# Score blocks and PV matmuls of the previous head group issued alternately in windowed attention

## The chip, the cores and the metric

One Trainium2 chip, all 8 cores. Each core runs the same program on one of the 8 samples of the batch; the cores exchange nothing. The metric is device time in microseconds of the slowest core. Engines are called PE (TensorE), DVE (VectorE), ACT (ScalarE), POOL (GpSimd) and SP (SyncE, which here only issues DMAs).

## What is computed

Two trunk layers over 4096 latent tokens of width 1024, with 256 context tokens. Layer 0 mixes tokens (spatial gating and a Fourier transform) and is not touched. Layer 1, which holds the change, is windowed grouped-query attention: 16 query heads of width 64 in 4 groups, each group of 4 heads sharing one key and value head. Queries are taken in blocks of 128 tokens.

```python
qb = lax.dynamic_slice_in_dim(qg, start, Q_BLOCK, axis=1)
s_win = jnp.einsum('bqkgd,bjkd->bkgqj', qb, kb).astype(jnp.float32) * scale
s_win = jnp.where(valid, s_win, NEG_INF)          # |qpos - kpos| <= 128
s_ctx = jnp.einsum('bqkgd,bjkd->bkgqj', qb, k_ctx).astype(jnp.float32) * scale
p = sink_softmax(jnp.concatenate([s_ctx, s_win], axis=-1), sink_b)
vals = jnp.concatenate([v_ctx, vb], axis=1)
return jnp.einsum('bkgqj,bjkd->bqkgd', p.astype(v.dtype), vals)
...
y = (o * jax.nn.silu(g)) @ w_out_c[i]
```

## The kernel before

Layer 0 writes its result to a scratch tensor in HBM; layer 1 reads it back tile by tile. A tile is 128 tokens, and there are 32 of them. Everything in layer 1 is issued in program order by one host loop; a small planner turns reads and writes of buffers into semaphore waits, and each engine executes its own instructions strictly in the order in which they were issued. The order of issue is written out by hand: two generators per tile, `stageA(t)` and `stageB(n)`, are advanced one step (to the next `yield`) at a time by the letters of `order` (L1282). In step t of the loop, letter `A` advances stage A of tile t, `l`, `a` and `n` stage A of tile t+1, `b` stage B of tile t-2 and `o` stage B of tile t-3.

Stage A (L1117): load of x; sum of squares, power on POOL and scaling (L1127); transposes into hT; five input projections of 8 matmuls of 128x512 each (two for q, one for k and v, two for the gate), into two PSUM banks in turn; rotary encoding of q and k (`rope`, L1085: three products on DVE from PSUM, then an add on POOL); gate by tanh on ACT and one DVE instruction (L1154); transposes of q and k.

Stage B (L1170), for a tile n: its key blocks are `blocks`: two of context (no mask), then the window's block n-1 (mask 0), n (no mask) and n+1 (mask 1). So an inner tile has five blocks, with masks on the third and on the fifth; tiles 0 and 31 have four. For each of the four head groups `kh`:

- `QK(kh)` (L1184): for each block one matmul of 128x512 into one of three PSUM banks (`pSt`: two called pZ and one called pS in the trace), an exp on ACT that reads the bank and writes a tile `PT` in bf16, and, for the masked blocks, a product with the mask, in turn on DVE and POOL. In an inner tile the third block's mask is therefore always on DVE, and the fifth's always on POOL.
- `PV(kh)` (L1205): for each of the 4 heads of the group (`hl`) and each block one matmul of 128x65 into the single accumulator `pO` (p_pA in the trace): 20 matmuls in an inner tile, then on DVE the denominator (L1220), its reciprocal (L1223) and a 128x256 product from PSUM, and on POOL the product with the gate into `o_` (L1227).

Then come the transposes of `o_` (oT), the output projection (16 matmuls) with the residual added on DVE, and, a step later, the final norm and the store.

The groups are staggered by one: QK(0), QK(1), PV(0), QK(2), PV(1), QK(3), PV(2), PV(3), with a `yield` behind each. With `order`, the sequence in one step of the loop is: QK(0); projection q0; QK(1), PV(0); projection q1; QK(2), PV(1); projection kv; QK(3), PV(2); projection g0; PV(3); projection g1; normalisation of the next tile; oT transposes; q and k transposes; hT transposes of the next tile; output projection. All matmuls are issued in `mm` (L328), all elementwise products of two tensors in `tt` (L344), all exps in `act` (L341), transposes in `tr` (L331).

Of the kernel before, what the change touches and what calls it, by code (L numbers as in the profile page):

```python
# [8 lines left out]
AF = mybir.ActivationFunctionType  # L9
ALU = mybir.AluOpType  # L10
# [285 lines left out]
class Builder:  # L296
# [695 lines left out]
    def layer1(self, d_x1, d_ctx1, d_out, ar):  # L992
        b = self
# [14 lines left out]
        maskb = b.sbt("maskb", [128, 256], BF16)  # L1008
# [4 lines left out]
        kTd = b.sbt("kTd", [128, 4, NR, 128], BF16)  # L1013
        Vp = b.sbt("Vp", [128, NR, 4, 65], BF16)
        kcT = b.sbt("kcT", [128, 4, 2, 128], BF16)
        Vc = b.sbt("Vc", [128, 2, 4, 65], BF16)
# [12 lines left out]
        pSt = [pZ[2], pZ[3], pS]  # L1029
# [45 lines left out]
        PT = [ar.alloc("PT%d" % i, [128, 512], BF16) for i in range(12)]  # L1075
# [94 lines left out]
        def stageB(n):  # L1170
            x_ = xs.pop(n)
            qTn = qT[n % 3]
            s_ = sg[n % 3]
            o_ = og[n % 2]
            blocks = [("c", 0, None), ("c", 1, None)]
            if n > 0:
                blocks.append(("w", (n - 1) % NR, 0))
            blocks.append(("w", n % NR, None))
            if n < NT - 1:
                blocks.append(("w", (n + 1) % NR, 1))  # L1180
            rounds = [blocks[i:i + 2] for i in range(0, len(blocks), 2)]
            ptss = {}

            def QK(kh):  # L1184
                pts = {}
                rt = 64 * (kh // 2)
                c4 = 4 * (kh % 2)
                for (kind, idx, mk) in blocks:
                    ps_ = self.next("pSt", pSt)
                    pt = self.next("PT", PT)  # L1190
                    if kind == "c":
                        lhs = kcT[:, kh, idx, :]
                        lb = kcT.b
                    else:
                        lhs = kTd[:, kh, idx, :]
                        lb = kTd.b
                    b.mm(ps_[:], lhs, qTn[:, c4:c4 + 4, :], True, True, [lb, qTn.b], [ps_.b])
                    b.act(pt[:], ps_[:], AF.Exp, [ps_.b], [pt.b], scale=0.125)
                    if mk is not None:
                        b.tt(b.pick("mask_eng", ["dve", "pool"]), pt.ap(0, 128, 0, [[128, 4], [1, 128]]), pt.ap(0, 128, 0, [[128, 4], [1, 128]]),  # L1200
                             maskb.ap(0, 128, mk * 128, [[0, 4], [1, 128]]), ALU.mult, [pt.b, maskb.b], [pt.b])
                    pts[(kind, idx)] = pt
                ptss[kh] = pts

            def PV(kh):  # L1205
                pts = ptss[kh]
                po = pO[0]
                for hl in range(4):
                    for bi2, (kind, idx, mk) in enumerate(blocks):
                        pt = pts[(kind, idx)]  # L1210
                        if kind == "c":
                            rhs = Vc[:, idx, kh, :]
                            rb = Vc.b
                        else:
                            rhs = Vp[:, idx, kh, :]
                            rb = Vp.b
                        b.mm(po[:, hl * 65:(hl + 1) * 65], pt[:, hl * 128:(hl + 1) * 128], rhs,
                             bi2 == 0, bi2 == len(blocks) - 1, [pt.b, rb], [po.b])
                dn = den[kh % 2]
                p.add("dve", lambda e, dn=dn, po=po, kh=kh: e.scalar_tensor_tensor(  # L1220
                    out=dn[:, 0:4], in0=po.ap(0, 128, 64, [[65, 4]]), scalar=2.0, in1=esink[:, 4 * kh:4 * kh + 4],
                    op0=ALU.mult, op1=ALU.add), [po.b, esink.b], [dn.b])
                p.add("dve", lambda e, dn=dn: e.reciprocal(out=dn[:, 4:8], in_=dn[:, 0:4]), [dn.b], [dn.b])  # L1223
                ot = on_t[kh % 2]
                b.tt("dve", ot.ap(0, 128, 0, [[64, 4], [1, 64]]), po.ap(0, 128, 0, [[65, 4], [1, 64]]),
                     dn.ap(0, 128, 4, [[1, 4], [0, 64]]), ALU.mult, [po.b, dn.b], [ot.b])
                b.tt("pool", o_[:, kh * 256:(kh + 1) * 256], ot[:], s_[:, kh * 256:(kh + 1) * 256], ALU.mult, [ot.b, s_.b], [o_.b])  # L1227

            QK(0)
            yield  # L1230
            QK(1)
            yield
            PV(0)
            yield
            QK(2)
            yield
            PV(1)
            yield
            QK(3)
            yield  # L1240
            PV(2)
            yield
            PV(3)
            yield
            oT = ogT[n % 2]
            pX = self.next("pXr", self.pXs)
            for c in range(8):
                b.tr(pX[:, c * 128:(c + 1) * 128], o_[:, c * 128:(c + 1) * 128], self.identB[:], [o_.b, self.identB.b], [pX.b])
            b.cp("act", oT.ap(0, 128, 0, [[1, 1024]]), pX[:], [pX.b], [oT.b])
            yield  # L1250
            for cb in range(2):
                pz = self.next("pzin", pZ[0:2])
                for k in range(8):
                    b.mm(pz[:], oT[:, k, :], wo1[:, k, cb * 512:(cb + 1) * 512], k == 0, k == 7, [oT.b, wo1.b], [pz.b])
                b.tt("dve", x_[:, cb * 512:(cb + 1) * 512], pz[:], x_[:, cb * 512:(cb + 1) * 512], ALU.add, [pz.b, x_.b], [x_.b])
            yield
            s2 = ss2[n % 2]
            b.sumsq(x_, s2)
            b.rstd_from_ss(s2)
            p.add("dve", lambda e: e.scalar_tensor_tensor(out=x_[:], in0=x_[:], scalar=s2[:, 3:4], in1=fg[:],  # L1260
                                                          op0=ALU.mult, op1=ALU.mult), [x_.b, s2.b, fg.b], [x_.b])
            p.dma("sp", d_out.ap()[n * 128:(n + 1) * 128, :], x_[:], reads=[x_.b])
            yield
# [12 lines left out]
        def stepB(n):  # L1276
            if 0 <= n < nb_run:
                if n not in gB:
                    gB[n] = stageB(n)
                next(gB[n], None)  # L1280
# [115 lines left out]
```

How the kernel before makes its waits and increments, by code:

```python
            def body(e):  # L127
# [11 lines left out]
                            need[key] = val  # L139
                    if op.is_dma and op.pre_dma_wait > 0:
                        key = ("d", ename, op.dma_slot)
                        if need.get(key, 0) < op.pre_dma_wait:
                            need[key] = op.pre_dma_wait
                    for key, val in need.items():
                        if waited.get(key, 0) >= val:
                            continue
                        waited[key] = val
                        sem = esem[key[1]] if key[0] == "e" else dsem[key[1]][key[2]]
                        e.wait_ge(sem, val)
                        stats[ename][1] += 1
                    inst = op.fn(e)
                    stats[ename][0] += 1
                    if op.is_dma:
                        inst.then_inc(dsem[ename][op.dma_slot], 16)
                    elif op.signal:
                        inst.then_inc(esem[ename], 1)
                if ename in dsem:
                    nd = self.dma_count[ename]
                    for s in range(len(dsem[ename])):
                        cnt = (nd - 1 - s) // self.N_DMA_SEMS + 1 if nd > s else 0
                        if cnt > 0 and waited.get(("d", ename, s), 0) < 16 * cnt:
                            e.wait_ge(dsem[ename][s], 16 * cnt)
```

## Time and profile before

| | |
|---|---|
| median of 3 runs | 2234.87 us (2233.01 to 2234.95) |
| profiled execution | 2229.83 us; span of its slowest core 2228.3 us |
| spans of the 8 cores | 2214.5 to 2228.3 us |
| mean granted PE clock of the cores | 0.868 to 0.873 of full |
| attention loop (layer 1, 32 tiles) | from about 1280 us to the end |
| busy shares of the span | PE 68%, DVE 48%, ACT 30%, POOL 26% |

The profile is of one execution, on its slowest core. PE's busy time has modelled ends: a 128x512 matmul is shown as 0.38 us long though the next one starts 0.216 us after it, so a short wait can be covered by the tail of the matmul before. Idle time stands in brackets behind the instruction that it precedes, with what released it. Some matmul records are missing, so counts of matmuls in a row can be short by a few.

### The profile page before, as it was taken

Reading aid. Unit: us, or ns where it says so; the run is one execution under the profiler, and the core shown is the slowest. Engines: PE = TensorE matmul, PEld = TensorE weight load, DVE = VectorE, ACT = ScalarE, POOL = GpSimd, SP = SyncE. Lnnn points to the kernel's source line nnn. Section 1 sums busy time; section 2 is a strip of 40 time slices with the busy share of each in tenths; the row PEclk is TensorE's granted clock in tenths of the full one; section 3 lists DMA queues with packets and bytes.
Section 4 is the critical chain, followed back from the end, with each engine's and each line's share of the span. In section 5 each row is a group of like instructions: output and inputs, shape, how many; then the busy total and the mean of one; then the engine's idle time right before and its main releaser. Section 6 shows DMA issues by size and latency. Waiting matters only on the chain.

```text
span 2228.3 us, 33003 instructions; the slowest of 8 cores (2214.5 to 2228.3 us)
## 1 busy us (share of the span) xinstructions
PE 1509.2 (68%) x10838; PEld 806.7 (36%) x10992; DVE 1066.6 (48%) x1741; ACT 659.7 (30%) x1111; POOL 589.0 (26%) x752
## 2 busy tenths in 40 slices
PE   5403566655298888888630578877777887777785
PEld 4301222544144444443520243333444443434442
DVE  0103355455344444443112456666666666666663
ACT  0110233445111111111010144444444444444443
POOL 0031121000222222222002234443344444434442
PEclk9656788766599999999875799999999999999998
DMA  6562332000423332331766001111100111110000
GB/s 193 159 182 76 119 118 86 1 1 17 145 86 113 112 107 108 111 113 67 224 210 210 10 1 39 39 39 39 39 30 29 39 39 39 39 39 34 26 30 39
DMA packets 67995, 175.18 MB, mean 79 GB/s; under 512 B 5490, under 2 KB 34034, under 8 KB 67316
## 3 DMA queue, kind: packets, MB, share of 16 engines
q1 hardware_dynamic: 51892, 145.80, 19.4%
q10 hardware_dynamic: 15936, 27.27, 4.0%
q8 instruction: 91, 1.49, 0.3%
q14 instruction: 76, 0.62, 0.1%
HBM read 138.44 MB, written 34.60 MB: 78 GB/s over the span
## 4 chain that ended last, share of the span: by engine, by line
PE 54%; DVE 11%; DMA 11%; issue 10%; ACT 9%; POOL 4%; DVEq 0%; ACTq 0%; SPq 0%; POOLq 0%
PE p_pZ L328 38%; ACT main L341 6%; PE p_pA L328 5%; PE p_pS L328 4%; DMA main<-ada_w 3%; PE p_pB L328 3%; DVE main L344 3%; PE p_pX L331 3%; ACT main L354 2%; DVE main L356 2%; DVE s_junk L478 2%; DVE s_xn L1127 2%; DMA main<-w_in_c 2%; POOL main L344 2%; DMA main<-w_in_ab 2%
## 5 line engine op out<-in xcount | busy, mean ns | idle before, releaser
L328 PE MATMUL p_pZ<-main 128*128 128x512 bf16 (+5 forms) x4755 | 1050.3, 373 | 199.0 <-DMA main<-ada_w 50.9
L328 PEld LDWEIGHTS p_pZ<-main 128*128 128x128 bf16 (+4 forms) x4894 | 476.8, 119 | 664.2 <-issue 354.1
L344 POOL TENSOR_TENSOR main<-main 128x512 bf16<-128x512 bf16 (+4 forms) x434 | 474.3, 1102 | 899.9 <-ACT main L341 342.9
L341 ACT ACTIVATE main<-p_pZ 128x512 bf16<-128x512 f32 (+1 forms) x506 | 286.4, 607 | 519.6 <-PE p_pZ L328 314.2
L344 DVE TENSOR_TENSOR main<-p_pZ,main 128x512 f32<-128x512 f32 (+2 forms) x480 | 247.2, 532 | 337.2 <-PE p_pZ L328 302.1
L331 PE MATMUL p_pX<-s_identB,s_xn 128*128 128x128 bf16 x648 | 57.0, 239 | 235.0 <-DVE s_xn L348 105.0
L328 PE MATMUL p_pS<-main 128*128 128x512 bf16 (+5 forms) x688 | 153.9, 316 | 39.5 <-ACT main L341 18.7
L344 DVE TENSOR_TENSOR main<-main 128x512 bf16<-128x512 bf16 (+2 forms) x133 | 127.5, 959 | 99.5 <-ACT main L341 71.2
L328 PE MATMUL p_pA<-main 128*128 128x65 bf16 (+1 forms) x2775 | 160.7, 210 | 4.1 <-DVE main L344 2.6
L354 ACT CAST main<-p_pZ 128x512 bf16<-128x512 f32 (+1 forms) x122 | 85.2, 716 | 245.3 <-PE p_pZ L328 172.0
L341 ACT ACTIVATE main<-p_pS 128x512 bf16<-128x512 f32 x210 | 127.9, 609 | 100.5 <-PE p_pS L328 100.4
L331 PEld LDWEIGHTS p_pX<-s_identB,s_xn 128*128 128x128 bf16 x648 | 46.0, 107 | 255.7 <-issue 248.9
L328 PEld LDWEIGHTS p_pA<-main 128*128 128x128 bf16 x2784 | 119.6, 97 | 46.9 <-issue 4.6
L356 DVE CAST main<-p_pZ 128x512 bf16<-128x512 f32 (+1 forms) x61 | 60.9, 1022 | 99.5 <-ACT main L354 43.8
L328 PE MATMUL p_pB<-main 128*128 128x512 bf16 (+3 forms) x460 | 83.0, 344 | 34.8 <-ACT main L341 22.2
L328 PEld LDWEIGHTS p_pS<-main 128*128 128x128 bf16 (+3 forms) x690 | 60.9, 115 | 116.4 <-issue 77.7
L344 DVE TENSOR_TENSOR main<-p_pX,main 128x1024 bf16<-128x1024 bf16 x81 | 98.4, 1215 | 6.2 <-PE p_pX L331 5.8
L344 DVE TENSOR_TENSOR main<-p_pA,main 128x256 f32<-128x256 f32 (+2 forms) x161 | 86.0, 534 | 25.5 <-DVE main L1223 11.6
L478 DVE SCALAR_TENSOR_TENSOR s_junk<-main 128x1024 bf16<-128x1024 f32 x68 | 82.8, 1218 | 6.3 <-DMA main<-ctx_scratch 5.7
L1154 DVE SCALAR_TENSOR_TENSOR main<-main,p_pZ 128x512 f32<-128x512 f32 x64 | 44.0, 688 | 70.9 <-PE p_pA L328 34.7
L354 ACT COPY main<-p_pX 128x1024 bf16<-128x1024 bf16 (+1 forms) x76 | 62.6, 823 | 46.7 <-PE p_pX L331 46.5
L331 PE MATMUL p_pX<-s_identB,main 128*64 128x128 bf16 (+1 forms) x788 | 53.1, 235 | 33.6 <-DVE main L344 28.8
(72 smaller groups left out, 836.9 us busy)
## 6 DMA issues: line engine op xcount, KB each, us to landing
main<-x SPq DMA_DIRECT2D x96, 512.0 KB, 4.0
x_scratch<-main SPq DMA_DIRECT2D x32, 512.0 KB, 2.6
main<-x_scratch SPq DMA_DIRECT2D x32, 512.0 KB, 3.2
out<-main SPq DMA_DIRECT2D x32, 512.0 KB, 2.6
main<-ada_w SPq DMA_DIRECT2D x12, 1024.0 KB, 8.4
main<-ada_w ACTq DMA_DIRECT2D x12, 1024.0 KB, 7.4
main<-w_out_ab SPq DMA_DIRECT2D x12, 512.0 KB, 3.9
main<-w_in_ab ACTq DMA_DIRECT2D x8, 640.0 KB, 4.2
```

The source lines that it names most:

```text
L328: self.p.add("pe", lambda e: e.matmul(out=out, lhsT=lhsT, rhs=rhs, start=start, stop=stop), reads, writes)
L331: self.p.add("pe", lambda e: e.transpose(out=out, in_=in_, identity=ident), reads, writes)
L341: self.p.add("act", lambda e: e.activation(out=out, in_=in_, func=func, **kw), reads, writes)
L344: self.p.add(eng, lambda e: e.tensor_tensor(out=out, in0=in0, in1=in1, op=op), reads, writes)
L354: self.p.add("act", lambda e: e.copy(out=out, in_=in_), reads, writes)
L356: self.p.add(eng, lambda e: e.tensor_copy(out=out, in_=in_), reads, writes)
L478: self.p.add("dve", lambda e: e.scalar_tensor_tensor(out=self.junk[:], in0=x_[:], scalar=1.0, in1=x_[:], op0=ALU.mult, op1=ALU.mult, accum ...
L1127: self.p.add("dve", lambda e: e.scalar_tensor_tensor(out=n_[:], in0=x_[:], scalar=s0[:, 3:4], in1=Arow1[:], op0=ALU.mult, op1=ALU.mult), [ ...
L1154: p.add("dve", lambda e, s_=s_, pz=pz, gb=gb: e.scalar_tensor_tensor(out=s_[:, gb * 512:(gb + 1) * 512], in0=s_[:, gb * 512:(gb + 1) * 512 ...
```

## The change

In stage B, `QK` and `PV` are split. `q(kh, i)` issues one block of QK (matmul, exp, mask); it returns at once where a tile has fewer blocks. `pv(kh, hl)` issues the matmuls of one head of PV, and behind the fourth head also the denominator, reciprocal and the two products. Group 0's QK is issued as before. Then, for each kh from 1 to 3, blocks of QK(kh) and heads of PV(kh-1) are issued alternately in two parts with a `yield` behind each, and the fifth block of QK(kh) is issued after the fourth head of PV(kh-1), with the instructions that belong to it. PV(3) is alone as before. The number of `yield`s is unchanged.

```diff
-            def QK(kh):
-                pts = {}
...
-                for (kind, idx, mk) in blocks:
...
+            def q(kh, i):
+                if i >= nb:
+                    return
+                kind, idx, mk = blocks[i]
...
+                b.mm(ps_[:], lhs, qTn[:, c4:c4 + 4, :], True, True, [lb, qTn.b], [ps_.b])
+                b.act(pt[:], ps_[:], AF.Exp, [ps_.b], [pt.b], scale=0.125)
+                if mk is not None:
+                    b.tt(b.pick("mask_eng", ["dve", "pool"]), pt.ap(0, 128, 0, [[128, 4], [1, 128]]),
+                         pt.ap(0, 128, 0, [[128, 4], [1, 128]]), maskb.ap(0, 128, mk * 128, [[0, 4], [1, 128]]),
+                         ALU.mult, [pt.b, maskb.b], [pt.b])
+                ptss.setdefault(kh, {})[(kind, idx)] = pt
+
+            def pv(kh, hl):
...
+                    b.mm(po[:, hl * 65:(hl + 1) * 65], pt[:, hl * 128:(hl + 1) * 128], rhs,
+                         bi2 == 0, bi2 == nb - 1, [pt.b, rb], [po.b])
+                if hl < 3:
+                    return
...
-            QK(0)
+            for i in range(5):
+                q(0, i)
             yield
-            QK(1)
-            yield
-            PV(0)
...
-            PV(3)
+            for kh in range(1, 4):
+                q(kh, 0)
+                pv(kh - 1, 0)
+                q(kh, 1)
+                pv(kh - 1, 1)
+                yield
+                q(kh, 2)
+                pv(kh - 1, 2)
+                q(kh, 3)
+                pv(kh - 1, 3)
+                q(kh, 4)
+                yield
+            for hl in range(4):
+                pv(3, hl)
             yield
```

## Rows read from the trace of the kernel before

**Rows 1.** The page: busy us (share of the span) and instructions of each engine.

```profile
PE 1509.2 (68%) x10838; PEld 806.7 (36%) x10992; DVE 1066.6 (48%) x1741; ACT 659.7 (30%) x1111; POOL 589.0 (26%) x752
```

**Rows 2.** Stages: length, busy PE, PEld, DVE, ACT, POOL, clock, DMA share, GB/s.

```profile
1500.00:1600.00 100.00, 79.87 (x657) 40.84 (x667) 64.85 (x129) 47.02 (x88) 43.79 (x53) 0.97 0.09 33
```

**Rows 3.** PE's waits, 1500 to 2100 us: total us, times, longest.

```profile
PE p_pX L331 <- DVE s_xn L1127: 41.8, 20, 2.4
PE p_pZ L328 <- ACT main L341: 25.2, 54, 0.7
PE p_pB L331 <- POOL main L344: 23.1, 20, 1.4
PE p_pS L328 <- ACT main L341: 12.5, 27, 0.5
```

**Rows 4.** Timeline of PE, QK(1), PV(0), projection q1: start us, us, instruction.

```profile
1614.15 0.38 PE L328 MATMUL p_pS<-main 128*128 128x512 bf16 x1
...
1615.42 0.38 PE L328 MATMUL p_pS<-main 128*128 128x512 bf16 x1 [0.46 <-ACT main L341]
1615.91 0.38 PE L328 MATMUL p_pZ<-main 128*128 128x512 bf16 x1
1616.13 0.77 PE L328 MATMUL p_pA<-main 128*128 128x65 bf16 x20
1616.95 1.89 PE L328 MATMUL p_pZ<-main 128*128 128x512 bf16 x8
1618.67 0.38 PE L328 MATMUL p_pS<-main 128*128 128x512 bf16 x1
```

**Rows 5.** Timeline of ACT: first exps of QK(0), of QK(1).

```profile
1610.98 1.08 ACT L341 ACTIVATE main<-p_pZ 128x512 bf16<-128x512 f32 x2 [7.88 <-PE p_pZ L328]
...
1614.68 0.60 ACT L341 ACTIVATE main<-p_pS 128x512 bf16<-128x512 f32 x1 [1.15 <-PE p_pS L328]
```

**Rows 6.** Timeline of DVE: mask(0,2), rope q0, mask(1,2), 128x256 product, mask(2,2).

```profile
1612.66 0.43 DVE L344 TENSOR_TENSOR main<-main 128x512 bf16<-128x512 bf16 x1 [1.18 <-ACT main L341]
1614.42 1.55 DVE L344 TENSOR_TENSOR main<-p_pZ,main 128x512 f32<-128x512 f32 x3 [1.34 <-PE p_pZ L328]
1616.36 1.37 DVE L344 TENSOR_TENSOR main<-main 128x512 bf16<-128x512 bf16 x1 [0.39 <-ACT main L341]
...
1618.19 0.42 DVE L344 TENSOR_TENSOR main<-p_pA,main 128x256 f32<-128x256 f32 x1
...
1620.67 1.37 DVE L344 TENSOR_TENSOR main<-main 128x512 bf16<-128x512 bf16 x1 [0.39 <-ACT main L341]
```

**Rows 7.** Timeline of POOL: mask(0,4); rope's add; mask(2,4); mask(3,4) with product(2).

```profile
1613.68 1.15 POOL L344 TENSOR_TENSOR main<-main 128x512 bf16<-128x512 bf16 x1 [6.88 <-ACT main L341]
...
1616.18 1.27 POOL L344 TENSOR_TENSOR main<-main 128x512 bf16<-128x512 f32 x1 [1.35 <-DVE main L344]
...
1621.72 1.33 POOL L344 TENSOR_TENSOR main<-main 128x512 bf16<-128x512 bf16 x1
...
1626.00 1.83 POOL L344 TENSOR_TENSOR main<-main 128x512 bf16<-128x512 bf16 x2 [0.48 <-ACT main L341]
```

**Rows 8.** Timeline of PE: last projection of the step, oT transposes.

```profile
1627.78 1.89 PE L328 MATMUL p_pZ<-main 128*128 128x512 bf16 x8
1631.10 0.61 PE L331 MATMUL p_pB<-s_identB,main 128*128 128x128 bf16 x8 [1.43 <-POOL main L344]
```

**Rows 9.** Tile 30, no projections left: POOL's masks, and PV(3) on PE.

```profile
2178.22 1.15 POOL L344 TENSOR_TENSOR main<-main 128x512 bf16<-128x512 bf16 x1 [6.10 <-ACT main L341]
...
2185.83 1.83 POOL L344 TENSOR_TENSOR main<-main 128x512 bf16<-128x512 bf16 x2 [0.75 <-ACT main L341]
...
2187.12 0.65 PE L328 MATMUL p_pA<-main 128*128 128x65 bf16 x16 [0.16 <-POOL main L344]
```

**Rows 10.** Two steps of the loop, each between two scalings (L1127); columns as Rows 2.

```profile
1544.43:1573.01 28.58, 22.47 (x189) 11.65 (x192) 19.33 (x38) 13.74 (x26) 12.49 (x15) 1.00 0.10 38
1573.01:1603.33 30.32, 24.04 (x189) 12.25 (x192) 19.47 (x38) 13.70 (x25) 12.49 (x15) 0.94 0.09 35
```

More of the change, by code:

```diff
@@ L1182, in stageB @@
             ptss = {}
-            def QK(kh):
-                pts = {}
-                rt = 64 * (kh // 2)
-                c4 = 4 * (kh % 2)
-                for (kind, idx, mk) in blocks:
[L1189 to L1203, printed above, removed]
@@ L1205, in PV @@
-            def PV(kh):
+            nb = len(blocks)
+            def q(kh, i):
+                if i >= nb:
+                    return
+                kind, idx, mk = blocks[i]
+                c4 = 4 * (kh % 2)
+                ps_ = self.next("pSt", pSt)
+                pt = self.next("PT", PT)
+                if kind == "c":
+                    lhs, lb = kcT[:, kh, idx, :], kcT.b
+                else:
+                    lhs, lb = kTd[:, kh, idx, :], kTd.b
+                b.mm(ps_[:], lhs, qTn[:, c4:c4 + 4, :], True, True, [lb, qTn.b], [ps_.b])
[5 more added lines that the diff above has]
+                ptss.setdefault(kh, {})[(kind, idx)] = pt
@@ L1206, in PV @@
+            def pv(kh, hl):
                 pts = ptss[kh]
                 po = pO[0]
[L1208 to L1218, printed above, removed]
+                for bi2, (kind, idx, mk) in enumerate(blocks):
+                    pt = pts[(kind, idx)]
+                    if kind == "c":
+                        rhs, rb = Vc[:, idx, kh, :], Vc.b
+                    else:
+                        rhs, rb = Vp[:, idx, kh, :], Vp.b
+                    b.mm(po[:, hl * 65:(hl + 1) * 65], pt[:, hl * 128:(hl + 1) * 128], rhs,
+                         bi2 == 0, bi2 == nb - 1, [pt.b, rb], [po.b])
+                if hl < 3:
+                    return
@@ L1227, in PV @@
                 b.tt("pool", o_[:, kh * 256:(kh + 1) * 256], ot[:], s_[:, kh * 256:(kh + 1) * 256], ALU.mult, [ot.b, s_.b], [o_.b])
-            QK(0)
+            for i in range(5):
+                q(0, i)
             yield
-            QK(1)
-            yield
-            PV(0)
[L1234 to L1242, printed above, removed]
-            PV(3)
+            for kh in range(1, 4):
[12 more added lines that the diff above has]
+                pv(3, hl)
             yield
```

## The prediction

> **What bounds the kernel now.** I read the page first. TensorE (PE) is busy 68% of the span [rows 1]; a 100 us window in the middle of the attention loop shows PE 79.9, DVE 64.9, ACT 47.0, POOL 43.8 us busy [rows 2]. No engine is full, so the order of waits decides. The waits of PE over 600 us, 20 steps of the loop, name four causes: x normalised for the next tile (41.8 us), exps that free a score bank (25.2 + 12.5), POOL's last product before the oT transposes (23.1) [rows 3]. Nowhere among them is a wait of PV for a mask: PV's operands are always ready. That is what the change can spoil.
>
> All times below are relative to T = 1610.45, the start of QK of head group 0 in one step (its first exp starts at 1610.98 [rows 5], and an exp starts 0.53 after its matmul: 1614.15 to 1614.68 [rows 4, 5]). One QK of five blocks takes 1614.15 to 1616.13 = 1.98 us, where five matmuls at the spacing of 0.216 (eight in 1.72) would take 1.08: with three banks the fourth matmul waits for the first exp (1615.42) and the fifth for the second (1615.91) [rows 4]. PV then takes 0.82, an input projection 1.72; a loop segment (QK, PV, projection) is 4.52 us [rows 4]. The gap that the change aims at is thus 0.90 us per QK, though the wait row shows only 0.46 of it, the modelled matmul tail being counted busy.
>
> **The change, part by part.** No instruction is added or removed: 20 score matmuls, 20 exps, 80 PV matmuls, masks, divisions and products stay, and no DMA and no queue of SP is touched. The number of yields is the same, so projections and transposes keep their places between the steps.
>
> (a) PE order. QK(k) and PV(k-1) were one after the other; now each fifth of PV sits behind a score matmul. If all operands were ready: score matmuls at 0, 0.42, 0.84, 1.27 (first exp frees its bank: 1.27 = 1615.42 - 1614.15) and 1.76, PV quarters of 0.205 between them, end 1.98. That is 1.98 for 2.80: 0.82 us saved for each of three segments, 2.46 us a step. QK(0) and PV(3) stay alone.
>
> (b) When PV(0) first needs its mask. POOL's mask of block 4 of QK(0) ends at 1613.68 + 1.15, T + 4.38 [rows 7]. Every PV quarter contracts over all five blocks, so its fifth matmul needs that mask. Before, PV(0) started at T + 5.68, after. Now PV(0) reaches it at T + 3.70 + 0.216 + 0.16 = 4.08 and waits to 4.52 (POOL's end to PE 0.14: 2186.98 to 2187.12 [rows 9]). So 0.4 of the gain is lost.
>
> (c) POOL's queue changes order, and this decides. The product `ot * s_` and the division before it are issued with the last PV quarter, and `q(kh, 4)`, whose mask goes to POOL, comes after it. Before, POOL ran mask(k,4), then product(k-1); now product(k-1), then mask(k,4). DVE's order (mask(k,2), then the division chain of PV(k-1)) is as it was, and ACT's too. But PV(k)'s first quarter now needs mask(k,4), which stands behind product(k-1), which needs all of PV(k-1), which needed mask(k-1,4). A ring closes through PE, ACT, DVE and POOL. Behind the waiting matmul the whole PE queue stands: the other quarters, three score matmuls, the projection.
>
> One turn of the ring, from the end M of mask(k-1,4): PE resumes at 0.14; q(k,1) at 0.18, q(k,2) two slots of 0.42 later at 0.60; its exp at 1.20 (behind the exp before, spacing 0.49); DVE's mask 0.70 after the start of that exp (1616.36 - 1615.66, the third exp of that QK by this spacing) at 1.90, 0.43 long if POOL is idle [rows 6]. PV(k-1) is done by then. Division chain, from the mask's end to the end of the 128x256 product on DVE: 1617.73 to 1618.61, 0.9, so 3.23. POOL follows a DVE result after 0.21 (1615.97 to 1616.18): 3.44; product 0.70 (1.83 for the pair less 1.15 [rows 7]); mask 1.15: 5.29. A turn takes 5.3 us against the segment of 4.52.
>
> The first turn is longer. The exp of q(1,2) starts at 5.58, DVE's mask at 6.28, while POOL adds rope's halves from 5.73 to 7.00. Such a mask took 1.37 and ended 0.28 after POOL's add (1617.45, 1617.73) [rows 6, 7]: here at 7.3. Chain 8.2, product 8.4 to 9.1, mask to 10.26. So M1 = 10.26 where it was 8.33 (1617.45 + 1.33), M2 = 15.55, M3 = 20.84. PE's work between two of them (1.66 + 1.72 + 0.42 us) ends before the mask does, so nothing of PE's order pays. PV(3) resumes at 20.98; the last projection starts 0.6 later at 21.6. Before, it started at 1627.78 [rows 8], T + 17.3. **Each step loses 4.25 us.**
>
> I took 1.15 for POOL's mask. Rows show 1.15 and 1.33 [rows 7]; the longer one ran while DVE's own mask (1620.67 + 1.37) ended [rows 6], which in the new order lies before it. With 1.33 each time the step would lose 4.8.
> The Trainium skill, page SBUF — State Buffer, section Who interferes with whom, says that a DVE instruction with two SBUF inputs and a GpSimd instruction that reads SBUF exclude each other, but one with a single SBUF input does not contend. By that rule rope (one input from PSUM) leaves POOL's mask at the short value; without it the long value is as good, and the forecast would be 16 us higher. No row of before shows this mask beside rope alone.
>
> (d) Is any of it given back at the step's end? PE idles 1.43 us before the oT transposes, for the last product on POOL, and 2.1 before the hT transposes, for the normalised tile (41.8 over 20) [rows 3, 8]. PV(3) now ends just before the last projection, so the first idle shrinks to some 0.4. But the second is tied to the end of that projection (tanh on ACT, gate on DVE, sum of squares, POOL's power, scaling), and moves along with it: nothing comes back through it. If the chain were bound by oT instead, the loss would be 4.25 - 1.0 = 3.2. That and a ring with every price at its lowest (5.1 a turn, no contention in the first) give 3.2 to 3.3; a ring of 5.7 and a first turn of 6.2 give 5.2.
>
> (e) Ends of the loop. Steps 1 to 29 have the ring. Step 0 has its only mask in block 3, before the last quarter, and step 31 in block 2; there no order flips, and QK plus PV of four blocks is 1.65 for 1.69, nothing. Step 30 has no projections: its M0 is 1.15 after 2178.22, three turns of 5.3 put M3 at 2195.3, and PV(3) passes its mask at 2195.4 instead of 2187.12 [rows 9]: 8.3 us lost. (PV(3) there waits 0.16 for POOL, where no projection lies between: the mechanism, at work already.)
>
> **The sum.** 29 x 4.25 + 8.3 = 131.5 us. The profiled execution spans 2228.3 us on its slowest core and took 2229.8, 5.0 below the median 2234.87; I add to the median: 2366.
>
> **The rivals.**
> Loop bound by the ring, as above: 2366, own range 2335 (3.2 a step) to 2394 (5.2). For it: it follows from program order alone. Against: only that prices come from one step.
> Rival one, the clock also falls in the new waits (2 us each, three a step). Of two steps in a row (from one scaling of the next tile to the next) one has the full granted clock, 2.4 GHz, throughout and lasts 28.58 us, the other has 0.94 on average, a stretch of it at 1.2 GHz, and lasts 30.32 [rows 10], so a dip costs 1.7 where PE bounds. Inside the ring PE has slack, and only the 0.42 ahead of q(k,2) doubles: 0.4 a turn, 1.2 a step, 35 us: 2401. Before such a stretch PE has idled and done transposes only, while the new waits lie between dense matmuls, which speaks against this rival.
> The Trainium skill, page TensorE: Matmul & The Clock Gate, section A second HAM failure mode: psum-queue depth-cycling, says that short idles between groups of matmuls can make the clock oscillate. By it this rival would be the rule.
> Rival two, the other side: faster. If mask(k,4) were ready when PV(k) asks, (a) and (b) hold: 2.46 - 0.42 = 2.0 a step, 59 us, 2176. The place is POOL between product(k-1) and mask(k,4); it decides for faster once a turn falls below 4.5 - 0.8 = 3.7 us. The turn holds 1.85 us of POOL and 1.3 of DVE work alone, plus exps, so I see no way down to it.
> Rival three, the interleave changes nothing because POOL keeps pace with the old segment: a turn of 4.5, first one 5: 0 to 5 us, about 2237.
>
> **Chances.** Ring 0.80, clock as well 0.10, faster 0.06, no change 0.02, slower by little 0.02. About 0.2% is what a measurement of this kernel can tell from no change. So faster 0.06, same 0.02, slower 0.92. The range from 2325 to 2408 takes in the ring's own range and the clock's value.
>
> **What would show it.** PE's waits in the loop should name POOL for PV (`p_pA`), about 1.6 to 2.1 us three times a step and 0.4 in the first; the exp waits should shrink, since score matmuls are now apart. POOL should show the 128x256 product ahead of the 128x512 mask. M1, M2, M3 should be 5.3 apart, DVE's masks mostly 0.43. The step should be 4.25 longer, 32.8 without and 34.6 with a clock dip, with PE's busy share near 0.70. Wrong if no PV wait for POOL appears, if oT's wait stays at 1.4, if the granted clock in the loop is below 0.93, or if the loss sits in step 30 only.

## The result and the profile after

The changed kernel takes 2384.23 us (median), the kernel before 2234.91 in the same comparisons: ratio 1.0672, 95% interval 1.0653 to 1.0692, so 6.7% slower, or 149 us. Some executions of any kernel here run in a slower state, and the ratios compare only those that do not. Its profiled execution took 2378.45 us; the spans of the cores are 2359.9 to 2376.9 us, and all eight cores are longer.

Busy us (share of the span) and instructions of each engine, to be held against [rows 1]:

```profile
PE 1558.1 (66%) x10838; PEld 836.8 (35%) x10992; DVE 1019.5 (43%) x1741; ACT 670.9 (28%) x1111; POOL 576.9 (24%) x752
```

The instruction counts are the same. DVE and POOL are busy for less time; PE is busy 49 us more and ACT 11, but the share of PE falls from 68% to 66%. Most of the lost time lies in waits. PE's waits over 700 us, again 20 steps of the loop (total us, times, longest):

```profile
PE p_pA L328 <- POOL main L344: 89.7, 77, 1.7
PE p_pX L331 <- DVE s_xn L1127: 54.5, 20, 3.1
PE p_pB L331 <- POOL main L344: 10.4, 20, 0.8
...
PE p_pZ L328 <- ACT main L341: 7.0, 15, 0.5
PE p_pA L328 <- DVE main L344: 4.1, 20, 0.6
PE p_pS L328 <- ACT main L341: 2.8, 6, 0.5
```

Against [rows 3]: the waits for an exp went from 37.7 us to 9.8, as the interleave is meant to do. In their place stands a wait that was not there, PV (`p_pA`) for POOL, 89.7 us, four times a step. The wait for the last product before oT fell from 23.1 to 10.4, and that for the normalised tile rose from 41.8 to 54.5.

Where it happens, in one ordinary step, on PE's timeline (start us, us, instruction, idle before it and what ended it). T is 1730.15 here, 3.23 us ahead of POOL's mask(0,4) as in [rows 7]:

```profile
1734.07 0.29 PE L328 MATMUL p_pA<-main 128*128 128x65 bf16 x4
1734.68 0.19 PE L328 MATMUL p_pA<-main 128*128 128x65 bf16 x1 [0.32 <-POOL main L344]
...
1738.45 0.32 PE L328 MATMUL p_pA<-main 128*128 128x65 bf16 x4 [0.15 <-DVE main L344]
1740.43 0.19 PE L328 MATMUL p_pA<-main 128*128 128x65 bf16 x1 [1.66 <-POOL main L344]
...
1744.45 0.22 PE L328 MATMUL p_pA<-main 128*128 128x65 bf16 x2 [0.34 <-ACT main L354]
1745.67 0.19 PE L328 MATMUL p_pA<-main 128*128 128x65 bf16 x1 [1.00 <-POOL main L344]
...
1748.93 0.40 PE L328 MATMUL p_pA<-main 128*128 128x65 bf16 x4
1750.97 0.65 PE L328 MATMUL p_pA<-main 128*128 128x65 bf16 x16 [1.64 <-POOL main L344]
1751.46 1.89 PE L328 MATMUL p_pZ<-main 128*128 128x512 bf16 x8
1753.85 0.61 PE L331 MATMUL p_pB<-s_identB,main 128*128 128x128 bf16 x8 [0.51 <-POOL main L344]
```

In each group the first four matmuls of the first PV quarter run (in the third group with 0.34 us for ACT between them), then the fifth stands until POOL's mask is there: 0.32, 1.66, 1.00 and 1.64 us. The last projection starts at T + 21.31. POOL in the same step:

```profile
1733.38 1.15 POOL L344 TENSOR_TENSOR main<-main 128x512 bf16<-128x512 bf16 x1 [6.88 <-ACT main L341]
...
1738.45 3.06 POOL L344 TENSOR_TENSOR main<-main 128x256 bf16<-128x256 f32 x3 [1.31 <-DVE main L344]
1743.69 1.83 POOL L344 TENSOR_TENSOR main<-main 128x256 bf16<-128x256 f32 x2 [2.18 <-DVE main L344]
...
1748.99 1.83 POOL L344 TENSOR_TENSOR main<-main 128x256 bf16<-128x256 f32 x2 [2.57 <-DVE main L344]
```

The pieces that begin at 1738.45, 1743.69 and 1748.99 are product(k-1) first (out<-in 128x256), then the mask. In [rows 7] the mask came first. POOL idles 1.3 to 2.6 us ahead of each pair, until DVE's product is there, and PE then idles while POOL works the pair off (from 1738.77 to 1740.43 in the first). Each engine waits for the other in turn: the ring.

Two steps of the loop, from one scaling of the next tile to the next (columns as in [rows 2]):

```profile
1723.03:1757.26 34.23, 24.55 (x189) 12.54 (x192) 17.76 (x38) 13.94 (x25) 12.06 (x15) 0.95 0.08 31
...
1653.13:1688.67 35.54, 25.73 (x189) 13.07 (x192) 17.81 (x38) 13.94 (x25) 12.08 (x15) 0.90 0.08 31
```

A step lasts 34.2 to 35.5 us where [rows 10] show 28.58 and 30.32. Over 28 steps of each trace the mean is 34.58 against 29.94. No step of the changed kernel keeps the full clock. Of the 28, 16 have one slow stretch at 1.2 GHz of some 4 us (granted clock 0.95) and 12 have twice as much (0.90); before, 22 had one and 6 had none. Read in windows of 0.5 us, the 12 are of two kinds. In 4 it is one stretch of 7.5 us, next to the scaling, where the single ones lie too. In the other 8 a second stretch begins inside the ring, 17.5 to 18.6 us behind the scaling. In each of these 8 it begins within about 1 us of the end of PV(1)'s wait of 1.66 us for POOL, as here:

```profile
1601.50 0.19 PE L328 MATMUL p_pA<-main 128*128 128x65 bf16 x1 [1.66 <-POOL main L344]
...
1602.80 3.70 PE L328 MATMUL p_pZ<-main 128*128 128x512 bf16 x9
...
1612.55 0.65 PE L328 MATMUL p_pA<-main 128*128 128x65 bf16 x16 [1.69 <-POOL main L344]
```

### The profile page after: what moved, and what is told of

The parts are those of the page before. It is cut to its first block, busy times and chain, and to the rows that moved or that the text cites. A ratio compares the mean times of both kernels' runs of the same rounds, so it can differ in the third digit from the quotient of the medians.

```text
span 2376.9 us, 32970 instructions; the slowest of 8 cores (2359.9 to 2376.9 us)
## 1 busy us (share of the span) xinstructions
PE 1558.1 (66%) x10838; PEld 836.8 (35%) x10992; DVE 1019.5 (43%) x1741; ACT 670.9 (28%) x1111; POOL 576.9 (24%) x752
## 4 chain that ended last, share of the span: by engine, by line
PE 43%; issue 13%; DVE 12%; POOL 12%; DMA 10%; ACT 9%; DVEq 0%; ACTq 0%; POOLq 0%; SPq 0%; another core or an unknown queue 0%
PE p_pZ L328 29%; POOL main L344 9%; ACT main L341 6%; DVE main L344 4%; PE p_pA L328 4%; DMA main<-ada_w 3%; PE p_pS L328 3%; PE p_pB L328 3%; PE p_pX L331 3%; ACT main L354 2%; DVE s_junk L478 2%; DVE main L356 2%; DVE s_xn L1127 2%; DMA main<-w_in_c 2%; DMA main<-w_in_ab 2%
## 5 line engine op out<-in xcount | busy, mean ns | idle before, releaser
L328 PE MATMUL p_pZ<-main 128*128 128x512 bf16 (+5 forms) x4775 | 1082.2, 380 | 169.2 <-DMA main<-ada_w 51.3
L344 POOL TENSOR_TENSOR main<-main 128x512 bf16<-128x512 bf16 (+4 forms) x434 | 461.8, 1076 | 1040.3 <-ACT main L341 340.1
L328 PEld LDWEIGHTS p_pZ<-main 128*128 128x128 bf16 (+4 forms) x4894 | 487.8, 121 | 606.1 <-issue 310.6
L328 PE MATMUL p_pA<-main 128*128 128x65 bf16 (+1 forms) x2775 | 236.0, 211 | 159.6 <-POOL main L344 133.9
L328 PEld LDWEIGHTS p_pA<-main 128*128 128x128 bf16 x2784 | 157.8, 98 | 276.7 <-issue 199.9
L344 DVE TENSOR_TENSOR main<-main 128x512 bf16<-128x512 bf16 (+2 forms) x133 | 80.4, 604 | 221.4 <-ACT main L341 193.2
L328 PE MATMUL p_pS<-main 128*128 128x512 bf16 (+5 forms) x668 | 148.8, 319 | 22.6 <-DVE main L356 9.6
L354 ACT CAST main<-p_pZ 128x512 bf16<-128x512 f32 (+1 forms) x122 | 85.2, 716 | 240.0 <-PE p_pZ L328 170.9
L354 ACT COPY main<-p_pX 128x1024 bf16<-128x1024 bf16 (+1 forms) x76 | 62.6, 823 | 49.7 <-PE p_pX L331 49.5
```

Source lines behind the costliest of these rows:

```text
L328: self.p.add("pe", lambda e: e.matmul(out=out, lhsT=lhsT, rhs=rhs, start=start, stop=stop), reads, writes)
L344: self.p.add(eng, lambda e: e.tensor_tensor(out=out, in0=in0, in1=in1, op=op), reads, writes)
L354: self.p.add("act", lambda e: e.copy(out=out, in_=in_), reads, writes)
```

## The experiments

All times are given as the ratio to the kernel before on the same chip, with its 95% interval; a ratio of 0.01 is 22 us.

**POOL's order alone put back.** PE's order stays the changed one; only the division chain and the product are issued later.

```diff
                 b.mm(po[...], ..., bi2 == 0, bi2 == nb - 1, [pt.b, rb], [po.b])
-                if hl < 3:
-                    return
+            def ev(kh):
+                po = pO[0]
                 dn = den[kh % 2]
...
                 q(kh, 4)
+                ev(kh - 1)
                 yield
...
+            ev(3)
```

> The changed kernel with the division chain and the POOL product of PV(k-1) issued one place later, behind the fifth score block of QK(k). PE's order stays the changed one, so POOL runs mask(k,4) before product(k-1) again. Ring theory (POOL's order closes the ring): the turn is from a mask to the exp of the fifth block and its mask, about 4.05 us instead of 5.3, next to PE's own 3.8, so the last projection starts at T + 17.2 against 17.3 before the change; tile 30 loses some 4 us; about 2236 us (2225 to 2250), that is all of the 149 us gone. Rival (the alternation of small and large matmuls on PE itself costs, by weight loads or by broken rows of matmuls): PE's order is untouched here, so the time stays within 2370 to 2390.

Measured: 1.0007 (0.9981 to 1.0033), 2245.45 us. The whole loss is gone while PE issues exactly the same matmuls in the same order, so the mixing of large and small matmuls is not what cost. PE in one step of this kernel:

```profile
1561.82 0.19 PE L328 MATMUL p_pA<-main 128*128 128x65 bf16 x1 [0.27 <-POOL main L344]
...
1565.82 0.44 PE L328 MATMUL p_pA<-main 128*128 128x65 bf16 x5 [0.38 <-DVE main L344]
...
1569.92 0.49 PE L328 MATMUL p_pA<-main 128*128 128x65 bf16 x5 [0.22 <-DVE main L344]
...
1574.28 0.65 PE L328 MATMUL p_pA<-main 128*128 128x65 bf16 x16 [0.45 <-POOL main L344]
1574.77 1.89 PE L328 MATMUL p_pZ<-main 128*128 128x512 bf16 x8
```

PV waits 0.27, 0.38, 0.22 and 0.45 us instead, partly for POOL, partly for DVE, whose chain has to empty the only accumulator `pO`. The last projection starts at T + 17.47 (T = 1557.30), against 17.33 in the old order. So nothing is left of the interleave's own gain, 2.46 us on paper. The four waits make up 1.32 us of it, since the masks' lead over PV has gone; where the rest went was not traced.

**Mask engines exchanged,** in the changed kernel and, as a control, in the kernel before.

```diff
-                    b.tt(b.pick("mask_eng", ["dve", "pool"]), pt.ap(...), ...
+                    b.tt(b.pick("mask_eng", ["pool", "dve"]), pt.ap(...), ...
```

> The changed kernel with the two mask engines exchanged: third block's mask on POOL, fifth block's on DVE. The POOL mask is then issued ahead of product(k-1), and the DVE mask stands behind the division chain only. Ring theory: a turn is mask, rest of PV and QK, exp of block 4 (2.8 us), DVE mask 0.43 to 1.37, so 3.3 to 4.2, near PE's own 3.8 and below the old segment of 4.52: each step gains 1 to 2 us against the kernel before, 2175 to 2205 us, I say 2185. Rival (interleaving itself costs): 2370 or more. Rival (masks just come too late once PV stands close behind QK, on whatever engine): 2300 or more.

> Control: the kernel before with the same exchange of mask engines. PV has a whole QK and more behind its masks there, so all theories expect no change: 2225 to 2245 us. If it gains as much as the exchanged changed kernel gains, the interleave is worth nothing by itself.

Measured: 0.9888 (0.9824 to 0.9952), 2215.96 us, for the changed kernel; 1.0221 (1.0162 to 1.0280), 2291.37 us, for the control. The first is faster than both kernels, though by half of what I wrote and outside my range: with the full clock its step lasts 27.92 us, 0.65 less than before. The control was a miss. With the fifth mask on DVE, the division chain of PV(2) stands behind mask(3,4), and PV(3) needs the accumulator that the chain empties:

```profile
1820.13 0.93 PE L328 MATMUL p_pA<-main 128*128 128x65 bf16 x20 [0.64 <-DVE main L344]
```

In the old order with the old mask engines PV(3) has no such wait; here it is 0.64 us a step. The mean step is 1.54 us longer than before. Steps with one slow stretch last 31.2 us against 30.3, so 0.9 of it comes at the same clock, and the wait is the part of it that was read. The rest lies with the clock: none of its 28 steps has the full clock (22 with one slow stretch, 6 with twice as much).

**POOL's order alone changed, in the kernel before.** The matmuls stay in the old order; the fifth block's mask is issued behind PV(k-1).

```diff
-                    if mk is not None:
-                        b.tt(b.pick("mask_eng", ...
+                    if mk is not None and len(pts) < 4:
+                        mask(pt, mk)
+                    elif mk is not None:
+                        late.append((pt, mk))
...
             PV(0)
+            flush()
             yield
```

> The kernel before with only POOL's order changed: the fifth block's mask of QK(k) is issued after PV(k-1) and its product, as in the changed kernel, while the matmuls stay in the old order. Ring theory: the turn is then rest of PV 0.8, chain 0.9, product 0.9, mask 1.15, waits 0.25, about 4.0 us, below the segment of 4.52; only PV(1) waits, about 0.2 us a step: 2241 us (2233 to 2255). So the order on POOL alone is harmless, and the loss needs both parts. Rival (the order on POOL alone makes the loss): 2330 or more.

Measured: 1.0246 (1.0187 to 1.0304), 2297.46 us: neither 2241 nor 2330. The step at full clock is 30.44 us, 1.87 longer. PE shows where:

```profile
1777.21 0.77 PE L328 MATMUL p_pA<-main 128*128 128x65 bf16 x20
...
1779.54 0.29 PE L328 MATMUL p_pA<-main 128*128 128x65 bf16 x4
1781.41 0.65 PE L328 MATMUL p_pA<-main 128*128 128x65 bf16 x16 [1.58 <-POOL main L344]
```

PV(1) and PV(2) do not wait, as written. PV(3) does, 1.58 us: between it and QK(3) there is only PV(2) and one projection, no further QK. I had counted a segment of 4.52 us for every group; for the last one it is 2.5. So the order on POOL costs by itself, but only at the last group; the interleave brings all groups as close as that.

**A price put into the ring.** The POOL product of groups 0 to 2 is issued twice, in the changed kernel and in the kernel before.

```diff
                 b.tt("pool", o_[:, kh * 256:(kh + 1) * 256], ot[:], s_[...], ALU.mult, ...)
+                if kh < 3:
+                    b.tt("pool", o_[:, kh * 256:(kh + 1) * 256], ot[:], s_[...], ALU.mult, ...)
```

> The changed kernel with the POOL product of groups 0 to 2 issued twice in a row (0.70 us each, same result). Ring theory: it stands in each of the three turns, so a step pays 3 x 0.7 = 2.1 us, tile 30 too, 30 x 2.1 = 63 us: 2447 us (2430 to 2465). If POOL's queue had slack in front of the masks, it would cost nothing: 2384.

> The kernel before with the same doubled products. There the product of group k-1 stands behind the mask of group k, and the next mask comes a segment later, so all theories expect little: 2235 to 2250 us.

Measured: 1.1070 (1.1015 to 1.1126), 2479.82 us, 96 us above the changed kernel and above my range; and 0.9998 (0.9971 to 1.0026), 2239.86 us. The same 2.1 us a step are free outside the ring, and inside cost more than their own length: the mean step is 37.70, 3.12 longer. The rest goes with the clock: every step has two slow stretches or more, most of the added ones behind PV(1)'s wait, now 2.5 us, or behind PV(3)'s. This step has two (columns as in [rows 2]).

```profile
1810.74:1848.02 37.28, 26.52 (x192) 12.97 (x192) 17.86 (x37) 13.99 (x25) 14.26 (x18) 0.91 0.08 29
```

**Masked blocks first.** In QK the masked blocks come first, in each contraction of PV last; in both kernels.

```diff
-            rounds = [blocks[i:i + 2] for i in range(0, len(blocks), 2)]
+            pvb = sorted(blocks, key=lambda x: x[2] is not None)
+            blocks = sorted(blocks, key=lambda x: x[2] is None)
...
-                for bi2, (kind, idx, mk) in enumerate(blocks):
+                for bi2, (kind, idx, mk) in enumerate(pvb):
```

> The changed kernel with the masked blocks first in QK (their exps and masks then come first, and both masks are issued before product(k-1)) and last in each contraction of PV. Ring theory: POOL's mask no longer waits for the product of the previous group; what stands ahead of it on POOL is rope's add, whose end is 3.3 us into a segment, so the mask ends 4.6 in and the first PV quarter needs it at 4.1: some 0.5 us of wait in two or three segments. The interleave's 2.46 us a step less some 1.2: 2200 us (2170 to 2220). Rival (interleaving does not pay even with its operands ready): 2235 or more.

> Control: the kernel before with masked blocks first in QK and last in PV. Inner PVs have slack behind their masks; only PV(3), which has one projection and no QK between itself and its masks, could move. 2225 to 2245 us.

Measured: 0.9784 (0.9731 to 0.9836), 2194.85 us, the fastest of all; the control 0.9984 (0.9961 to 1.0007), 2235.95 us. So the interleave is worth 2% once no mask stands behind a product. A step at full clock is 27.48 us, 1.09 less than before, and PV's waits for POOL over 600 us are, with the wait for oT and one for ACT behind it:

```profile
PE p_pA L328 <- POOL main L344: 7.2, 21, 0.4
PE p_pB L331 <- POOL main L344: 26.3, 21, 1.5
PE p_pA L328 <- ACT main L354: 7.0, 21, 0.3
```

**One group interleaved at a time.** Only QK(1) with PV(0), and only QK(3) with PV(2).

```diff
             for kh in range(1, 4):
+                if not (kh == 1):
+                    for i in range(5):
+                        q(kh, i)
+                    yield
+                    for hl in range(4):
+                        pv(kh - 1, hl)
+                    yield
+                    continue
                 q(kh, 0)
```

> Only QK(1) and PV(0) are issued alternately; the other groups in the old order. Ring theory, one open turn: mask(1,4) ends at T + 10.6 as in the changed kernel, but PV(1) now comes after the whole of QK(2), at T + 9.9, so it waits 0.7 us, and nothing else waits: 29 steps of 0.65 and some 3 us for tile 30, 22 us above the kernel before, 2258 us (2246 to 2270). If the loss were the same for each interleaved group, it would be a third of 149: 2284.

> Only QK(3) and PV(2) are issued alternately. Ring theory: mask(3,4) stands behind product(2) and ends at T + 18.2, and PV(3) has one projection only between itself and QK(3), so it would start at T + 16.4 and waits 1.9: the last projection starts 1.6 later than before, 29 steps of 1.6 and 3 for tile 30, 50 us: 2288 us (2275 to 2300). If each interleaved group cost the same: 2284; so this run and the one for group 1 are to be read together: 22 and 50 by the ring, 50 and 50 by a cost per group.

Measured: 1.0075 (1.0050 to 1.0099), 2253.12 us, and 1.0338 (1.0303 to 1.0372), 2314.01 us. The order of the two is the ring's; group 3 costs four and a half times group 1. The second was above my range, though its wait has the size written: at full clock the step is 30.25, 1.68 longer. But 26 of its 28 steps have slow stretches, 13 of them twice as much as one or more. These rows are two steps with, and one without:

```profile
1731.43:1763.27 31.84, 24.22 (x189) 12.37 (x192) 19.23 (x38) 13.81 (x25) 12.50 (x15) 0.95 0.10 34
1763.27:1796.24 32.97, 25.21 (x189) 12.80 (x192) 18.32 (x38) 13.72 (x25) 12.45 (x15) 0.90 0.09 33
...
1927.32:1957.57 30.25, 22.74 (x189) 11.73 (x192) 19.09 (x37) 13.73 (x25) 12.51 (x15) 1.00 0.10 36
```

**What lowers the clock.** Both kernels are the one with group 3 interleaved, with matmuls of no use to the result put into one of PE's two waits, into a score bank that is free.

```diff
+        def filler(cnt):
+            bank = pSt[self.rr.get("pSt", 0) % 3]
+            for _ in range(cnt):
+                b.mm(bank[:], self.identB[:], winc[:, 0, 0:512], True, True, ...)
...
+            filler(7)
             for hl in range(4):
                 pv(3, hl)
```

In the second, `filler(6)` stands ahead of the hT transposes in stage A instead.

> The kernel in which only group 3 is interleaved, with 7 matmuls of 128x512 of no use to the result in front of PV(3), in PE's 1.7 us wait for POOL. They take 1.5 us at full clock, so the wait hides them and the ring is as it was: 1.7 us a step, 50 us. Clock theory A (the idle in the new wait keeps the clock down more often): with the wait filled, steps with two or more slow stretches go, the time falls from 2314 to about 2290 us. Clock theory B (the longer idle before the hT transposes, 2.71 instead of 2.07 us, does it): no change, 2305 to 2320.

> The same kernel with 6 such matmuls in front of the hT transposes instead, in the 2.71 us wait for the normalised tile (1.3 us at full clock, 2.6 at half). Clock theory B: the slow stretches after the transposes go, and with them up to 1.7 us of every step: 2250 to 2275 us. Clock theory A: those after the transposes stay, no gain beyond what is hidden: 2300 to 2320. If both fillers work, both waits count together.

Measured: 1.0327 (1.0294 to 1.0359), 2306.88 us, against 1.0338 without a filler, within the intervals; and 1.0084 (1.0064 to 1.0105), 2254.56 us. Filling the new wait (0.28 us of it is left) leaves the steps as they alternated; filling the one before hT takes nearly every slow stretch away, 26 of 28 steps at the full 2.4 GHz. Two rows of the first, then rows of the second:

```profile
1697.39:1730.34 32.95, 27.03 (x199) 13.41 (x199) 19.16 (x38) 13.73 (x25) 12.50 (x15) 0.90 0.09 33
1730.34:1762.16 31.82, 26.00 (x199) 13.13 (x199) 19.20 (x37) 13.80 (x25) 12.49 (x15) 0.95 0.09 35
```

```profile
1672.28 1.46 PE L328 MATMUL p_pZ<-main,s_identB 128*128 128x512 bf16 x6
1675.15 0.61 PE L331 MATMUL p_pX<-s_identB,s_xn 128*128 128x128 bf16 x8 [1.41 <-DVE s_xn L1132]
...
1673.61:1703.86 30.25, 24.19 (x199) 12.23 (x198) 19.09 (x38) 13.73 (x25) 12.50 (x15) 1.00 0.10 36
1703.86:1734.11 30.25, 24.31 (x199) 12.25 (x198) 19.13 (x37) 13.80 (x25) 12.50 (x15) 1.00 0.10 36
```

PE then idles 1.41 us there instead of 2.71, and the step is 30.25 us, as long as the few of the unfilled kernel that kept the full clock. So in this kernel, with its one new wait, nearly all slow stretches belong to the row of transposes and idle at the step's end. Nearly all, not all: in 2 of the 28 steps of the kernel without a filler a stretch begins right behind PV(3)'s wait of 1.7 us. With that wait filled there is none such, and with the filler before hT the two slow steps that are left are of this kind:

```profile
1362.92 0.65 PE L328 MATMUL p_pA<-main 128*128 128x65 bf16 x16 [1.68 <-POOL main L344]
1363.41 3.17 PE L328 MATMUL p_pZ<-main 128*128 128x512 bf16 x8
```

In the changed kernel, with three such waits a step, 8 of 28 steps have a stretch behind one of them. Neither filler was tried there, so how its clock loss divides between the two places is read from its trace alone.

## Why the prediction was right

The forecast was 2366 (2325 to 2408), slower with a chance of 0.92; 2384 lies 18 us above it.

(a) **PE order.** The exp waits went as said. The saving of 0.82 us a segment never showed by itself: with the mask out of the way it is 1.09 a step instead of 2.04 (masked blocks first). PV still waits there for one mask (0.34 us a step, PV(0) no longer) and for ACT (0.33); that leaves 0.7 of the 2.46 which was not traced. The wait for ACT (`L354`, the copy of the new tile's values into `Vp`) I had not seen at all: `Vp` is one buffer for the planner, so PV(2), now right behind the kv projection, waits 0.33 us for a copy that it does not read.

(b) **PV(0).** Wait of 0.4 forecast, 0.32 found, at T + 4.53 against 4.52.

(c) **The ring.** POOL's mask of group 1 ends at T + 10.14 (forecast 10.26), of group 2 at 15.38 (15.55), of group 3 at 20.68 (20.84), each 0.14 ahead of PE's row; turns of 5.24 and 5.30 (5.29). The last projection starts at T + 21.31 (21.6). DVE's mask took 1.00 in the first turn, where POOL's add lay beside it:

```profile
1736.42 1.00 DVE L344 TENSOR_TENSOR main<-main 128x512 bf16<-128x512 bf16 x1 [0.75 <-ACT main L341]
```

Restoring POOL's order removed the loss, the doubled product lengthened it and cost nothing elsewhere: the cause is shown. POOL's mask beside rope took its short value: product and mask from 1743.69 on took 1.83 together, as in [rows 7], with rope's products on DVE beside nearly all of the mask:

```profile
1744.47 1.02 DVE L344 TENSOR_TENSOR main<-p_pZ,main 128x256 f32<-128x256 f32 x3 [0.99 <-POOL main L344]
```

The rule of the Trainium skill, page SBUF — State Buffer, section Who interferes with whom, is in agreement with that row.

(d) **The step's end.** oT's idle fell to 0.51 (0.4 forecast), the one before hT went up, and nothing was given back. I had said that it would move along; that it grew (to 2.7, since oT and its transposes now start earlier after the projection) I had not priced.

(e) **The ends.** From the last scaling to the end of the span it is 101.2 us against 86.3, 14.8 more, for tiles 29 to 31; 4.25 + 8.3 = 12.6 was forecast.

**The sum.** 28 x 4.64 = 130, 14.8 at the end, 3.8 at the start of the loop: 148.6 between the two spans. Of the 4.64 us a step, an ordinary one with a single slow stretch is 34.23 against 30.26 with one before: 3.97 is the ring (forecast 4.25). The other 0.67 is the clock, the term I put at nothing in the likeliest case: every step now has a slow stretch where 22 of 28 had one, and 12 have twice as much. 28 x 0.67 = 19 us was missing from the sum. It did not show in full, since the ring came out 8 us below its term (28 x 0.28), while the ends and the start of the loop added 2 and 4. The total within 18 us is thus in part luck: an error of size in the ring hid part of the clock's. Of the signs of being wrong, the granted clock came to the very limit: 0.93 over the 28 steps, 0.96 before.

My rival on the clock named the new waits as the place and 0.4 us a turn as the price, 35 us in all if it came every time. It came in 8 of 28 steps, behind PV(1)'s wait. The price was of that size: in the step with the row at 1602.80 it is 11.05 us from the end of PV(1)'s wait to the end of PV(3)'s, and 10.54 in the ordinary step above. The rest of the stretch is hidden, as I had said for PE's slack: PV(2) behind it found its mask ready instead of waiting 1.0 us. The other slow stretches lie at the step's end, where the kernel before has them as well, and there my likeliest case had expected no more of them than before.

The rule of the Trainium skill, page TensorE: Matmul & The Clock Gate, section A second HAM failure mode: psum-queue depth-cycling, puts such losses on short idles between groups of matmuls. The 8 stretches behind waits of 1.66 us agree with it. In the kernel with group 3 alone, filling the idle of 1.7 us between matmuls moved the time by nothing that can be told from noise, so most stretches there have another place.

The rival "faster" was right in its condition: once mask(k,4) is ready when PV(k) asks, the kernel is faster than before, by 2.2%, not by the 2.6% of its 2176.

## What to carry to other kernels

When work is split and interleaved by hand, follow every instruction that is emitted with the pieces, on every queue: here the matmuls moved as intended, and a product that came along slipped ahead of a mask on POOL's queue and closed a ring through four engines. For each operand of the moved consumer, write down what stands ahead of its producer on that producer's queue, and do it for the last group too, which has less work behind it than the others. Then issue what the next consumer needs first (masked blocks first) before what only the end of the step needs.

## What the hardware showed that was not expected

- Six matmuls of 128x512 without use, 1.46 us on PE, put into an idle of 2.71 us, took 2.5% (ratio 1.0338 to 1.0084) off a kernel, and PE then kept 2.4 GHz in 26 of 28 steps. Whether the same filler helps the kernel before, the changed one or the one with masked blocks first was not tried; a step with a slow stretch is 1.7 us longer in the first and 1.4 to 2.0 in the last.
- A wait inside a ring cost more than its length: 2.1 us more of POOL work a step gave 3.12 us. Steps with two slow stretches, the second behind PV(1)'s wait, are about 36.9 us long against 34.3 to 35.0 before the doubling, so those two pay little beyond the 2.1; the rest goes with more slow stretches.
- A slow stretch can begin right behind a wait of 1.66 us between matmuls (8 of 28 steps of the changed kernel).
- A mask of 128x512 on DVE took 0.43 us with POOL idle, and 1.00 to 1.37 with POOL's add beside it (1.00 in the changed kernel, 1.37 in [rows 6]). In the changed kernel DVE is busy 47 us less for the same instructions: two of its four masks run while POOL waits in the ring.
